# One wait per unit instead of two, for the split weights of the R/K/V projections

**Profile.** How to read it: one execution, slowest core, us unless ns; L and a number is a source line. 1 busy time by engine, 2 the same in 40 slices (tenths; PEclk the granted TensorE clock), 3 DMA queues, 4 the chain that set the end, 5 groups by cost and what they waited for, 6 DMA issues and landing times. The chain is left out here.

```text
span 2198.8 us, 52635 instructions
## 1 busy us (share of the span) xinstructions
PE 2024.7 (92%) x22455; PEld 1757.2 (80%) x22455; DVE 1209.7 (55%) x1909; ACT 830.8 (38%) x1395; POOL 366.9 (17%) x387
## 2 busy tenths in 40 slices
PE   5899998799999988699999999998979998999998
PEld 3688886688788887699999999998645577888887
DVE  4864435566666664328767566665576524333333
ACT  2433223455555543226324233234325524422321
POOL 0000000566666662010000000003210010000000
PEclk8899998799999999799999999998989998999999
DMA  9577675001111000421222221212100013332332
GB/s 317 176 226 216 216 233 170 22 19 35 35 35 35 18 11 11 176 62 39 78 77 73 62 77 60 75 58 59 58 29 1 1 58 96 95 111 80 96 113 78
DMA packets 223496, 191.70 MB, mean 87 GB/s; under 512 B 12970, under 2 KB 208180, under 8 KB 222772
## 3 DMA queue, kind: packets, MB, share of 16 engines
q1 hardware_dynamic: 223284, 188.58, 27.5%
HBM read 170.73 MB, written 17.83 MB: 86 GB/s over the span
## 5 line engine op out<-in xcount | busy, mean ns | idle before, releaser
L541 DVE TENSOR_TENSOR ffn_lo<-ffn_raw,ffn_hi 128x1024 fp32r<-128x1024 f32 (+1 forms) x58 | 77.5, 1336 | 196.5 <-ACT ffn_hi L536 196.5
L561 PE MATMUL banks<-operand_hi,ffn_w_hi 128*128 128x384 f32 x464 | 155.7, 336 | 4.4 <-DVE operand_lo L507 4.4
L561 PE MATMUL banks<-operand_lo,ffn_w_hi 128*128 128x384 f32 x464 | 155.6, 335 | 0.0
L561 PE MATMUL banks<-operand_hi,ffn_w_lo 128*128 128x384 f32 x464 | 155.5, 335 | 0.0
L561 PE MATMUL banks<-mix_hi,proj_hi 128*128 128x386 f32 (+1 forms) x384 | 137.1, 357 | 15.5 <-DVE proj_lo L733 10.5
L561 PE MATMUL banks<-operand_hi,ffn_hi 128*128 128x512 f32 x352 | 138.6, 394 | 5.2 <-DVE operand_lo L507 2.8
L561 PE MATMUL banks<-operand_lo,ffn_hi 128*128 128x512 f32 x352 | 138.2, 393 | 0.0
L561 PE MATMUL banks<-operand_hi,ffn_lo 128*128 128x512 f32 x352 | 138.1, 392 | 0.0
L536 ACT CAST ffn_hi<-ffn_raw 128x1024 fp32r<-128x1024 f32 (+1 forms) x60 | 68.4, 1140 | 183.3 <-PE banks L561 182.3
L561 PE MATMUL banks<-mix_hi,proj_lo 128*128 128x386 f32 (+1 forms) x384 | 132.4, 345 | 0.0
L561 PE MATMUL banks<-mix_lo,proj_hi 128*128 128x386 f32 (+1 forms) x384 | 132.2, 344 | 0.0
(11 more groups left out here) (320 smaller groups left out, 5720.9 us busy)
## 6 DMA issues: line engine op xcount, KB each, us to landing
mod_raw<-in_mod_w SPq DMA_DIRECT2D x96, 512.0 KB, 5.2
ffn_raw<-in_ff_w SPq DMA_DIRECT2D x32, 1024.0 KB, 5.3
ffn_raw<-in_ff_w SPq DMA_DIRECT2D x46, 512.0 KB, 3.8
ffn_raw<-in_ff_w SPq DMA_DIRECT2D x16, 704.0 KB, 4.7
proj_raw<-in_rw_wr SPq DMA_DIRECT2D x16, 256.0 KB, 5.8
proj_raw<-in_rw_wk SPq DMA_DIRECT2D x16, 256.0 KB, 6.0
proj_raw<-in_rw_wv SPq DMA_DIRECT2D x16, 256.0 KB, 6.1
rwkv_out_raw<-in_rw_wo SPq DMA_DIRECT2D x8, 512.0 KB, 4.5
```

What stands on the lines that cost most here:

```text
L541: signal(eng, eng.tensor_tensor(self.lo[s][:, 0:k_tiles, :], self.raw[s][:, 0:k_tiles, :], self.hi[s][:, 0:k_tiles, :].bitcast(F32), ALU.s ...
L561: mm = pe.matmul(out, a, b, start=(first and n == 0), stop=(last and n == 2), skip_group_check=onto)
```

**Old kernel.**

- median of 3 runs: 2203.97 us (2200.7 to 2204.55)
- the profiled execution: 2200.6 us, its span 2198.8 us
- TensorE matmul busy: 2024.7 us, 92%
- VectorE busy: 1209.7 us, 55%
- ScalarE busy: 830.8 us, 38%
- mean granted TensorE clock: 0.958

**Task.**

```python
xx = centred_shift(h)
xr, xw, xk, xv, xa = (h + xx * mu[i] for i in range(5))
r = _heads(xr @ wr)
k = _heads(xk @ wk)
v = _heads(xv @ wv)
# beside them three low-rank products: xw @ w1, xa @ a1, (h + xx * mu[5]) @ g1
```

**Patch.** TensorE waited for part 2n ahead of k = 0 and for part 2n+1 ahead of k = 4. Now it waits for part 2n+1 ahead of k = 0 (`part` is 2n there, so the count is `w_at + 2n + 2`), and no more inside the unit. Loads, rounding, subtraction and products are as they were.

```diff
                     for k in range(CT):
                         part, j = 2 * n + k // HALF_K, k % HALF_K
-                        if j == 0:
-                            pe.wait_ge(w_rest, w_at + part + 1)
+                        if k == 0:
+                            pe.wait_ge(w_rest, w_at + part + 2)
                         if i == 0:
                             pe.wait_ge(mix_rest, CT * m + k + 1)
```

**Predicted.** TensorE was taken to bound the stage; 6 us of new waits at unit starts plus about 1 us of lower-clock products gave 2204 + 7 = 2211 us, with 2204 to 2217 us in 8 of 10 cases.

**Effect.** Change in run time: +0.24%.

| | before | with the change |
|---|---|---|
| median of 20 runs | 2204.15 us (2198.11 to 2210.65) | 2209.61 us (2201.1 to 2216.46) |
| ratio to before, 95% interval | | 1.0024 (1.0013 to 1.0035) |
| span of the profiled execution | 2198.8 us | 2206.0 us |
| mean granted TensorE clock | 0.958 | 0.960 |

The kernel is 5.5 us slower by the medians, 0.24%. The list of TensorE's waits from 50 to 372 us of the span, which answers to the earlier trace rows; columns: total, times, longest.

The account below looks back on a forecast made before the run.

Parts of the forecast that it names:

- The wait taken away was worth nothing: TensorE's waits at k = 4: claimed already met, so taking them away gives back next to nothing.
- Unit 0 swallows its later start: Unit 0: second half ready 3.7 us after the first product, nearly all swallowed because mixes pace the unit to its end.
- Unit 1: 2.0 us forecast: Start of unit 1: TensorE waits 2.0 us, as a mix rest on VectorE stands ahead of its second half.
- The later units: Late-issued loads: waits of about 1.3 us in unit 4, 1.4 in unit 10, 0.4 to 0.6 each in 18 and 21.
- some tenths elsewhere: Some tenths of a us spread over other units, whose second halves come at the very start of the unit.
- SyncE's hanging on a modulation block: Further on in the projections, loads are issued late where SyncE hangs on a modulation block; unit 4 would wait about 1.3 us.
- One microsecond for products at the lower clock after a pause: TensorE's products after a pause: about 1 us added for running at the lower clock.
- 7 us forecast: Whole kernel: 6 us of waits plus about 1 us of lower-clock products, 2204 + 7 = 2211 us.
- The way named by which the kernel could end not slower: Delayed units give loads more time, later waits vanish, only unit 1's 2 us stay: 2206 us; within 0.2% given 0.27.

**Why the prediction was right.**

**The main cause.** The stage goes through 24 units, one output tile each; a unit takes eight k tiles of input channels, and its weights come in two halves of four. The kernel is slower because TensorE, which is the bound of the projections, now stands still at the start of eight units whose second weight half is not yet there: 2.06, 1.23, 0.39, 1.04, 1.52, 0.38, 0.45 and 1.33 us, 8.4 us in all, in units 1, 4, 6, 9, 10, 15, 18 and 21. Before, it asked for that half four k tiles later, and by then it had come in every unit. Asking at k = 2, two tiles after the start, made no wait and no loss (360.79 us at the projections' end for 360.49, time -0.09%, interval -0.22 to +0.04%).

**The wait taken away was worth nothing, as forecast.** In the trace before, TensorE waited for the weights once, ahead of its first product, and never inside a unit. Unit 7, which has no pause in either trace, took 10.73 us in both.

**Unit 0 swallows its later start, as forecast.** Its pace is set by the mixes that VectorE makes for it. It began 3.8 us later and ended its products at 81.97 us, before at 81.98.

**Unit 1: 2.0 us forecast, 2.06 measured.** VectorE finished a mix rest ahead of this unit's second half, as the forecast had it. With the earlier wait in units 0 and 1 alone the kernel took +0.08% (-0.05 to +0.21%), so this is the smaller part.

**The later units: the mechanism held, the sum was 2.3 us short.** The forecast came to 4 us for them, for 6.3 measured, and named units 4, 10, 18 and 21 and some tenths elsewhere. Units 4, 10 and 18 came as said (1.23, 1.52, 0.45 us for 1.3, 1.4 and 0.4 to 0.6); unit 21 waited 1.33 us where 0.4 to 0.6 were counted, in part because its start was worked out from its end and a unit's usual length and not read; that unit was 0.3 us longer than usual, and the half was in fact 1.07 us late before the change. Unit 9 was not named: its half came 0.53 us ahead of its start before, and 1.04 us behind it after. Units 6 and 15, with 0.03 and 0.12 us to spare before, lost 0.4 us each. One execution does not give these differences for good: unit 9's half stood 0.29 and 1.04 us late in the traces of two other kernels that don't wait for it at the start, and there it followed a pause of 1.75 and 1.23 us at the end of unit 8, ahead of a low-rank product; in the trace before, that pause was 2.69 us, and TensorE came to unit 9 so much later. With the change the pause was 1.36 us. With the earlier wait in units 2 to 23 alone the kernel took +0.18% (0.06 to 0.31%), with 6.6 us of waits in the same seven units.

**That SyncE's hanging on a modulation block makes the halves late was right.** SyncE issues all loads in program order, so the weights stood behind a modulation load that waits for TensorE. With the weight loads issued ahead of that load, and the change in place, all seven later waits were gone, and the time was 0.9989 of before (0.9978 to 1.0000).

**One microsecond for products at the lower clock after a pause.** Behind the new waits it was 1.5 us, all of it in unit 1; the later seven brought no stretch of slow products right behind them. The unit 1 stretch, 1.5 us, is in all three traces in which unit 1 waits and in none of the other three. Other stretches come and go between executions: 1.5 us at the border of units 16 and 17 after the change, 1.5 us at that of units 8 and 9 before it, 1.6 us in unit 6 with the half awaited at k = 2.

**The total: 7 us forecast, 5.5 measured by the medians, and in part by luck.** The stage itself lost more than the 7 us, 10.5 us in the profiled pair, and 3.3 us of it were not there at the end; the prediction had neither, and the two nearly cancel. 2.6 us went in the first sixteen products of the recurrence, which ran at the higher clock after the change (2.85 us) and at the lower one before (5.49 us). That the change brings this isn't shown: in the other four kernels' traces the same products took 4.3 to 4.5 us, and 4.54 us with the earlier wait in units 2 to 23, where seven of the eight waits are. From the last projection product to the first load of the recurrence's output weights (`rw_wo`) the six traces show 535.4 (the change) to 542.3 us, with 538.8 before, one execution of each, so a difference of 3.3 us is within what single executions differ by. With the earlier wait in a part of the units, too, the time rose less than the stage's end moved (1.8 for 2.7 us in units 0 and 1, 4.0 for 6.6 us in units 2 to 23), within the intervals; what becomes of the rest in most executions stays open. The way named by which the kernel could end not slower, that the later waits vanish and only unit 1's 2 us stay, fell with the seven later waits: more time for one unit's loads did not free the next unit's, because each load is tied to TensorE's own progress in the unit ahead.

**What to carry to other kernels.**

A wait that is always met costs next to nothing (unit 7 took 10.73 us with its own at k = 4 and without it); to move it ahead of the point where the data is needed can only add waiting. Before merging two waits, read for every iteration when the later of the two is met and when the earlier place is reached: here the difference, read from one execution, named the five units that were late, 6.5 us together, for 8.4 us of waits in eight. Three units with up to half a microsecond to spare waited too, so a small margin in one execution is no margin. If the merged form is wanted, make the producer earlier first: an in-order queue that holds a load behind another one waiting for the consumer sets the time at which all later loads arrive.

**What the runs showed of the hardware that was not expected.**

Short pauses of TensorE were followed by products at either of its two clock levels, 1.2 and 2.4 GHz, and the traces don't settle what decides. Unit 1's pause of 2.06 us came nine microseconds and less after two pauses of 1.73 us in unit 0 and was followed by products 0.32 us apart (granted clock 0.57 from 86 to 90 us), 1.5 us lost beside the pause. The pauses of 1.23 and 1.52 us ahead of units 4 and 10, each after 12 us of nearly unbroken products, were followed by products at the full pace, those units taking 10.8 us as before. But neither the instructions ahead nor the length of the pause decides by itself. In unit 6, TensorE stands still ahead of a low-rank product, behind the same instructions in both of these traces, first the kernel before, then the one with the second half awaited at k = 2:

```profile
148.58 0.41 PE L561 MATMUL banks<-low_mix_hi,low_rank_hi 128*128 128x386 f32 x1 [2.14 <-DVE low_mix_lo L770]
148.83 0.34 PE L561 MATMUL banks<-low_mix_lo,low_rank_hi 128*128 128x386 f32 x1
```

```profile
148.97 0.56 PE L561 MATMUL banks<-low_mix_hi,low_rank_hi 128*128 128x386 f32 x1 [2.00 <-DVE low_mix_lo L772]
149.33 0.53 PE L561 MATMUL banks<-low_mix_lo,low_rank_hi 128*128 128x386 f32 x1
```

After 2.14 us of standing still the granted clock was 1.00 (148.6 to 152.1 us), after 2.00 us it was 0.51 (149.0 to 152.5 us), and eleven products cost 1.6 us more. At the handover to the recurrence the pause was 3.1 us in all six traces, and the sixteen products behind it took 2.85 us in one (clock 1.00), 4.3 to 4.5 us in four and 5.49 us in one (clock 0.50).
